# A hybrid decoder layer on eight cores: sample's row products on TensorE, output norms in pieces and folded into the gates

## The diff under test

It touches the end of the kernel in four ways. The row sums of S for the groups `G_RG`, `G_DG`, `G_O0` and `G_O1` are made by eight TensorE products each (`row_products`) and brought into SBUF by ScalarE, in place of VectorE (three groups) and of ScalarE with GpSimd (`G_O1`). The last units are put in another order: both units of S now come before the last unit of tile B. Ten of the 24 squares are taken some thirty slots earlier, one to a slot; the rest are split into four, four and six. The inverse roots move from GpSimd to VectorE, in two rounds of eleven dependent steps on columns, and the roots are no longer multiplied into the outputs but given as a scalar per head to the gates, so that one operation of 512 columns becomes four of 128. GpSimd keeps the product with the attention heads' norm weights alone.

```diff
-UNITS += [(G_O0, TILE_A), (G_O0, TILE_B), (G_O1, TILE_A), (G_O1, TILE_B), (G_O0, TILE_S), (G_O1, TILE_S)]
+UNITS += [(G_O0, TILE_A), (G_O0, TILE_B), (G_O1, TILE_A), (G_O0, TILE_S), (G_O1, TILE_S), (G_O1, TILE_B)]
...
-                   (G_R0, FIRST[G_R0] + 5 + _c), (G_D1, FIRST[G_D1] + 1 + _c), (G_R1, FIRST[G_R1] + 5 + _c),
-                   (G_RG, FIRST[G_R1] + 10 + _c if _c < 4 else SPLIT_AT[G_RG] + _c // 6),
-                   (G_DG, FIRST[G_RG] + (-1, -1, 0, 0, 2, 2, 3, 3)[_c]),
-                   (G_O0, FIRST[G_O0] + 2)):
+                   (G_R0, FIRST[G_R0] + 5 + _c), (G_D1, FIRST[G_D1] + 1 + _c), (G_R1, FIRST[G_R1] + 5 + _c)):
...
+PE_ROWS = [G_DQ, G_D0, G_RG, G_DG, G_O0, G_O1]
+PE_ROWS_AT = {0: [G_DQ], FIRST[G_D0]: [G_D0], FIRST[G_RG] + 1: [G_RG], FIRST[G_DG]: [G_DG], unit_at(G_O1, TILE_A): [G_O0, G_O1]}
...
+EARLY_SQUARES = [(0, i, h) for i in range(3) for h in range(2)] + [(1, i, h) for i in range(2) for h in range(2)]
+EARLY_SQUARES_AT = {FIRST[G_D1] + 3 + _n: _x for _n, _x in enumerate(EARLY_SQUARES)}
...
-            act.wait_ge(early_rows, g + 1)
-            act.activation(row_sum[g][:], os_bank[g][:], ACT.Copy, scale=1.0 / (P // QUADS)).then_inc(early_rows_ready, 1)
+            k = PE_ROWS.index(g)
+            act.wait_ge(early_rows, k + 1)
+            if g == G_RG:
+                act.wait_ge(z_ready, LAST_OF[G_D1] + 2)
+            if g == G_DG:
+                act.wait_ge(z_ready, LAST_OF[G_R1] + 2)
+            if g >= G_O0:
+                act.wait_ge(z_ready, LAST_OF[g - 2] + 2)
+            act.activation(row_sum[g % 2][:], os_bank[k % 2][:], ACT.Copy, scale=1.0 / (P // QUADS)).then_inc(early_rows_ready, 1)
...
-        def output_squares(kind):
-            act.wait_ge(o_kept, len(T_INDEX))
+        def output_square(kind, i, h):
+            chain.link(act.activation(aT[:, A_UNIT - P:], o_all[:, i, NH * kind + h, :], ACT.Square,
+                                      accum_out=o_ms[:, kind, NH * i + h:NH * i + h + 1]))
+        def early_square(kind, i, h):
+            act.wait_ge(av_done, T_PER_PAIR)
             if kind == 0:
-                act.wait_ge(fin_kept, 6)
+                act.wait_ge(fin_kept, 3)
             else:
-                act.wait_ge(joined, 1)
-            for i in range(3):
-                for h in range(NH):
-                    last = act.activation(p_all[:, 1, 0, 0:P], o_all[:, i, NH * kind + h, :], ACT.Square,
-                                          accum_out=o_ms[:, kind, NH * i + h:NH * i + h + 1])
-                    chain.link(last)
+                act.wait_ge(o_kept, T_PER_PAIR)
+            output_square(kind, i, h)
+        def late_squares(kind):
+            if kind == 1:
+                act.wait_ge(o_kept, len(T_INDEX))
+            else:
+                act.wait_ge(fin_kept, 5)
+            for i in range(2):
+                for h in range(2, NH):
+                    output_square(kind, i, h)
+            act.sem_inc(o_ms_ready, 1)
+        def sample_squares():
+            act.wait_ge(joined, 1)
+            act.wait_ge(fin_kept, 6)
+            for h in range(NH):
+                output_square(1, 2, h)
+            for h in range(2, NH):
+                output_square(0, 2, h)
             act.sem_inc(o_ms_ready, 1)
...
-        def last_row():
-            act.wait_ge(u_cols_ready, 1)
-            for c in range(DC):
-                n = DC * G_O1 + c
-                act.wait_ge(w_low, n + 1)
-                act.activation(raw_chunk(n), raw_chunk(n), ACT.Copy, scale=u_cols[:, c:c + 1]).then_inc(last_parts, 1)
...
+            if s in EARLY_SQUARES_AT:
+                early_square(*EARLY_SQUARES_AT[s])
+            if s == FIN_AT[1]:
+                late_squares(0)
+            if s == DIFF_NORM_AT:
+                late_squares(1)
             if s == RET_NORM_AT:
-                output_squares(0)
-            if s == DIFF_NORM_AT:
-                output_squares(1)
+                sample_squares()
...
-        def output_norms(kind):
-            pool.wait_ge(o_ms_ready, 2 - kind)
-            n = 3 * NH
-            link(pool.tensor_scalar(nt_x[:, 0:n], o_ms[:, kind, :], 1.0 / P, EPS, ALU.mult, ALU.add))
-            rsqrt_steps(pool, chain, o_rs[:, kind, :], nt_x[:, 0:n], nt_t[:, 0:n], nt_h[:, 0:n])
-            pool.sem_inc(o_rs_ready, 1)
-        def scale_outputs(kind, tiles):
+        def scale_outputs(tiles):
             for i in tiles:
-                o = o_all[:, i, NH * kind:NH * kind + NH, :]
-                last = pool.tensor_tensor(o, o, bc(o_rs[:, kind, NH * i:NH * i + NH].unsqueeze(2), [P, NH, P]), ALU.mult)
-                if kind:
-                    link(last)
-                    last = pool.tensor_tensor(o, o, bc(gout[:, 1:2, :], [P, NH, P]), ALU.mult)
-                last.then_inc((ret_scaled, diff_scaled)[kind], 1)
-        def last_row():
-            acc = row_sum[G_O1 % 2][:]
-            pool.wait_ge(z_ready, LAST_OF[G_DG] + 2)
-            for c in range(1, DC):
-                pool.wait_ge(last_parts, c + 1)
-                link(pool.tensor_tensor(acc, acc if c > 1 else raw_chunk(DC * G_O1), raw_chunk(DC * G_O1 + c), ALU.add))
-            pool.sem_inc(last_row_ready, 1)
...
-            if s == RET_NORM_AT:
-                output_norms(0)
-                scale_outputs(0, range(3))
             if s == DIFF_NORM_AT:
-                output_norms(1)
-            if s == DIFF_NORM_AT + 1:
-                scale_outputs(1, range(2))
-            if s == DIFF_NORM_AT + 2:
-                scale_outputs(1, [2])
-            if s == U_TURN_AT[2]:
-                last_row()
+                pool.wait_ge(o_ms_ready, 1)
+                scale_outputs(range(2))
+            if s == RET_NORM_AT + 1:
+                pool.wait_ge(o_ms_ready, 3)
+                scale_outputs([2])
...
+        def output_roots(tiles):
+            at, n = NH * tiles[0], NH * len(tiles)
+            dve.wait_ge(o_ms_ready, 2 if tiles[0] == 0 else 3)
+            x, t, h = (w[:, 0:2 * n].rearrange("p (k n) -> p k n", k=2) for w in (nt_x, nt_t, nt_h))
+            link(dve.tensor_scalar(x, o_ms[:, :, at:at + n], 1.0 / P, EPS, ALU.mult, ALU.add))
+            inverse_roots(o_rs[:, :, at:at + n], x, t, h)
+            for i in tiles:
+                part = o_rs[:, 1, NH * i:NH * i + NH]
+                step(dve.tensor_scalar(part, part, half_rstd[:, i:i + 1], None, ALU.mult))
+            chain.wait()
+            dve.sem_inc(roots_ready, 1)
...
-        def apply_ret(i):
-            o = heads_of(0, i)
-            dve.wait_ge(ret_scaled, i + 1)
-            dve.tensor_tensor(o, o, gates[i].rearrange("p (h e) -> p h e", h=NH), ALU.mult).then_inc(ret_applied, 1)
-        def apply_diff(i):
-            o = heads_of(1, i).rearrange("p h e -> p (h e)")
-            dve.wait_ge(gated, 3 + i + 1)
-            dve.wait_ge(diff_scaled, i + 1)
-            dve.scalar_tensor_tensor(out=o, in0=gates[3 + i], scalar=half_rstd[:, i:i + 1], in1=o, op0=ALU.mult, op1=ALU.mult
-                                     ).then_inc(diff_applied, 1)
+        def apply_gate(kind, i):
+            if kind:
+                dve.wait_ge(gated, 3 + i + 1)
+                dve.wait_ge(diff_scaled, i + 1)
+            for h in range(NH):
+                o, n = head_of(kind, i, h), NH * i + h
+                last = dve.scalar_tensor_tensor(out=o, in0=o, scalar=o_rs[:, kind, n:n + 1], in1=gates[3 * kind + i][:, h * P:(h + 1) * P],
+                                                op0=ALU.mult, op1=ALU.mult)
+            last.then_inc((ret_applied, diff_applied)[kind], 1)
...
-            if s <= RET_NORM_AT:
-                add_rows(s)
+            add_rows(s)
...
+            if s == RET_NORM_AT:
+                output_roots([0, 1])
+            if s == RET_NORM_AT + 1:
+                output_roots([2])
             if 0 <= s - RET_NORM_AT - 1 < 3:
-                apply_ret(s - RET_NORM_AT - 1)
-                add_rows(s)
+                apply_gate(0, s - RET_NORM_AT - 1)
...
-                    if g == G_O1:
-                        pe.wait_ge(last_row_ready, 1)
-                    elif g < G_RQ:
-                        pe.wait_ge(early_rows_ready, g + 1)
+                    if g in PE_ROWS:
+                        pe.wait_ge(early_rows_ready, PE_ROWS.index(g) + 1)
...
+            k, cols = PE_ROWS.index(g), u_cols if g >= G_O0 else xs_g
+            if g in (G_RG, G_DG):
+                pe.wait_ge(ot_kept[k % 2], 2)
+            if g >= G_O0:
+                pe.wait_ge(early_rows_ready, k - 1)
+                pe.wait_ge(u_cols_ready, 1)
             for c in range(DC):
                 n = DC * g + c
                 if c % 2 == 0:
                     pe.wait_ge(w_loaded[n // 2 % 8], 16 * loads_of(n // 2))
                 lanes = slice(P // QUADS * (c % QUADS), P // QUADS * (c % QUADS + 1))
-                last = pe.matmul(os_bank[g][lanes, :], bc(xs_g[:, c:c + 1], [P, P // QUADS]), raw_chunk(n),
```

(61 more changed lines are left out.)

## The program it belongs to

```python
h = rms_norm(x, norm_g)
rq, rk, rv, rg, dq, dk, dv, dg = split(h @ w_in)      # 8 groups of 512 columns
o_ret  = retention(rq, rk, rv)                        # 4 heads of 128
o_diff = diff_attend(dq, dk, dv, lam)                 # 4 heads of 128
o_ret  = rms_norm(o_ret, g_ret_out)                   # per head
o_diff = rms_norm(o_diff, g_diff_out) * (1 - lam_init)
u = concat([o_ret * silu(rg), o_diff * silu(dg)])
y = x + u @ w_out                                     # two halves of 512 columns
```

## Where the time went without the edit

| | before |
|---|---|
| time, median of 3 runs (lowest to highest) | 683.95 us (681.92 to 698.57) |
| the profiled execution | 682.02 us, span of its slowest core 680.2 us |
| spans of the eight cores | 668.9 to 680.2 us |
| busy: TensorE, VectorE, ScalarE, GpSimd | 605.6, 450.0, 340.4, 247.0 us |
| mean granted TensorE clock, by core | 0.959 to 0.972 |
| stretch 600 to 610 us: TensorE busy, granted clock | 9.23 us, 0.69 |
| stretch 610 to 620 us | 7.29 us, 0.83 |
| stretch 620 to 630 us | 7.34 us, 1.00 |
| stretch 630 to 640 us | 5.07 us, 0.85 |
| stretch 670 to 680 us | 3.78 us, 0.66 |

### One profiled run, no edit

One profiled execution on the slowest core, in us unless ns is written; L12 is line 12 of the kernel. 1 busy time (PEld: TensorE's weight loads), 2 busy tenths in 40 slices (PEclk: granted clock), 3 DMA queues, 4 the chain that ended last, 5 costly groups with the idle time before them and its releaser, 6 DMA issues.

```text
span 680.2 us, 9148 instructions; the slowest of 8 cores (668.9 to 680.2 us)
## 1 busy us (share of the span) xinstructions
PE 605.6 (89%) x2913; PEld 473.3 (70%) x2913; DVE 450.0 (66%) x830; ACT 340.4 (50%) x751; POOL 247.0 (36%) x539
## 2 busy tenths in 40 slices
PE   4869999978899988999898999979999899986695
PEld 3538778855677776787776777667787778764583
DVE  4565768887678576875465644645474668688777
ACT  4664677667444234435434544743343344667460
POOL 0047757674612111021256756661001101163224
PEclk9898999998999999999798999999999999978897
DMA  8967898544344344242346666431224221850520
GB/s 228 297 192 220 257 299 263 176 124 166 96 132 129 115 129 126 80 153 70 124 130 212 258 215 186 146 117 42 95 81 156 69 68 34 266 179 2 176 81 31
DMA packets 41100, 100.69 MB, mean 148 GB/s; under 512 B 4374, under 2 KB 18522, under 8 KB 41052
## 3 DMA queue, kind: packets, MB, share of 16 engines
q1 hardware_dynamic: 36316, 83.28, 38.3%
q0 software_dynamic: 4608, 16.78, 7.6%
q10 hardware_dynamic: 128, 0.03, 0.0%
HBM read 90.34 MB, written 9.74 MB: 147 GB/s over the span
## 4 chain that ended last, share of the span: by engine, by line
PE 33%; DVE 7%; POOL 4%; ACT 3%; issue 3%; DMA 1%; ACTq 0%; DVEq 0%; POOLq 0%
PE ps_z L1755 8%; PE ps_z L1756 7%; PE ps_z L1757 7%; PE ps_score L1829 2%; DVE sb_row_sum L1315 2%; DMA sb_sk<-cache_v,sb_page_lane 1%; ACT sb_p_all L1001 1%; PE ps_os L1867 1%; PE ps_score L1809 1%; PE ps_inner L1853 1%; PE ps_os L1915 1%; PE ps_score L1820 1%; PE ps_score L1810 1%; PE ps_turn L1840 1%; PE ps_z L1739 1%
## 5 line engine op out<-in xcount | busy, mean ns | idle before, releaser
L1755 PE MATMUL ps_z<-sb_w_hi,sb_x_hi 128*128 128x512 f32 x576 | 249.2, 433 | 18.4 <-DVE sb_x_lo L1293 12.8
L1757 PE MATMUL ps_z<-sb_w_hi,sb_x_lo 128*128 128x512 f32 x576 | 231.9, 403 | 0.0
L1756 PE MATMUL ps_z<-sb_w_lo,sb_x_hi 128*128 128x512 f32 x576 | 231.6, 402 | 0.0
L1293 DVE TENSOR_TENSOR sb_x_lo<-sb_x_raw,sb_x_hi 128x512 fp32r<-128x512 f32 x144 | 101.5, 706 | 107.7 <-ACT sb_x_hi L787 106.2
L1755 PEld LDWEIGHTS ps_z<-sb_w_hi,sb_x_hi 128*128 128x128 f32 x576 | 112.7, 196 | 54.4 <-issue 11.0
L1757 PEld LDWEIGHTS ps_z<-sb_w_hi,sb_x_lo 128*128 128x128 f32 x576 | 112.1, 195 | 26.2
L787 ACT CAST sb_x_hi<-sb_x_raw 128x512 fp32r<-128x512 f32 x144 | 89.1, 620 | 75.5 <-PE ps_z L1757 64.6
L1756 PEld LDWEIGHTS ps_z<-sb_w_lo,sb_x_hi 128*128 128x128 f32 x576 | 112.9, 196 | 19.1
L925 ACT ACTIVATE sb_p_all<-ps_score,sb_block_stats 128x1024 f32<-128x1024 f32 x24 | 26.8, 1117 | 75.1 <-DVE sb_block_stats L1437 75.1
L1208 POOL TENSOR_TENSOR sb_sk<-sb_sk,sb_turned_part 128x128 f32<-128x128 f32 x20 | 10.4, 522 | 133.0 <-DVE sb_turned_part L1419 133.0
L1208 POOL TENSOR_TENSOR sb_sk<-sb_sk,sb_z_sq 128x128 f32<-128x128 f32 x20 | 11.3, 563 | 126.2 <-DVE sb_z_sq L1419 125.8
(11 more groups left out here) (324 smaller groups left out, 1066.9 us busy)
## 6 DMA issues: line engine op xcount, KB each, us to landing
sb_x_raw<-x_turned SPq DMA_DIRECT2D x72, 512.0 KB
sb_p_all<-x_rows SPq DMA_DIRECT2D x18, 512.0 KB, 5.2
sb_w_raw<-w_all SPq DMA_DIRECT2D x14, 512.0 KB, 6.5
sb_v_d<-w_all SPq DMA_DIRECT2D x12, 512.0 KB, 6.3
sb_p_all<-w_all SPq DMA_DIRECT2D x10, 512.0 KB, 7.1
out_v<-sb_v_d SPq DMA_DIRECT2D x8, 512.0 KB
out_k<-sb_dk_buf SPq DMA_DIRECT2D x12, 256.0 KB
sb_table<-c_rope_ret SPq DMA_DIRECT2D x37, 64.0 KB, 3.6
```

The lines of the kernel that those rows point to most:

```text
L1293: dve.tensor_tensor(x_lo[n % X_RING][:], x_raw[x % 2][:, 4 * half:4 * half + 4, :], x_hi[n % X_RING][:], ALU.subtract).then_inc(x_low, 1)
L1755: pe.matmul(z[:], hi(c), w_hi[w % W_RING][:], start=(c == 0), stop=False)
L1756: pe.matmul(z[:], hi(c), w_lo[w % W_RING][:], start=False, stop=False)
L1757: last = pe.matmul(z[:], lo(c), w_hi[w % W_RING][:], start=False, stop=(c == DC - 1))
```

## Expected

No single engine was full at the kernel's end; a chain of waits across engines bound it. About 5.5 us up to the first transpose plus 2.3 in the tail made 7.8 of 683: 675 us, 668 to 681 in 8 of 10 cases.

## Measured

The edit saved 1.1% of the run time.

| | before | after |
|---|---|---|
| median of 6 runs (lowest to highest) | 684.83 us (680.47 to 698.72) | 676.15 us (674.01 to 690.68) |
| ratio, undisturbed runs alone | | 0.9889, 95% interval 0.9849 to 0.9930 |
| span of the profiled execution's slowest core | 680.2 us | 674.7 us |
| spans of the eight cores | 668.9 to 680.2 us | 662.8 to 674.7 us |

The change takes 1.1% off, about 7.6 us of 683.

What follows compares the result with a forecast made beforehand.

Steps and rivals of the forecast that it cites:

- Ahead of the gates: Before the gates: eight of twelve squares leave a block ending at 601 us and VectorE drops row sums; 2.5 us gain.
- The state update: Sample's state update, stretched while GpSimd scales outputs (two scalings in 2.21 us); GpSimd has less to do, about 2 us gain.
- The second block of squares: Twelve squares ending at 626.3 us, before the first transpose, become six; no gain of its own was stated.
- The roots on VectorE: Before the first transpose: 5 us of GpSimd roots become two VectorE rounds of some thirteen steps, about 3 us each.
- The net gain up to the first transpose: All changes up to the first transpose, which waits 4.93 us till 637.72: about 5.5 us net gain.
- The tail: From the projection's second unit's end (657.4 us): last tile unit moves behind the sample's; 20.7 us against 23, gain 2.3.
- The chance of a slower kernel: VectorE's dependent roots delay gates and low parts, 8 us of TensorE products fall on its path: 687 us; over 2% slower 0.03.

## Review

### Why the forecast time was right, and two of its steps were not

The main cause: VectorE ended last on the way to the first transpose of the gated outputs, and the sample's row sums of the two gate groups left it. With these sums alone put back on VectorE, the kernel's end came 4.8 us later, counted from a common point 84 us ahead of the end (TensorE's product for the third last key tile), out of a gain of 7.56 us; TensorE makes the same sums in 1.9 us a group and had the room. Undoing the tail alone (order of the last units, row sums of the output projection) cost 2.1 us, taking all squares late 1.7. The three add to 8.6 against 7.56, so they overlap with each other and with what the change made worse. What it is worth to give the roots to the gates as scalars was not tested apart.

- The time: 675 us was forecast, 676.15 was measured. The sum of gains was 7.8 us forecast and 7.56 in the traces.
- Ahead of the gates, 2.5 us were counted, for eight squares less on ScalarE and for row sums less on VectorE. The last key tile's product came 13.92 us behind the common point before and 11.43 after: 2.5. It was mostly the row sums: put back on VectorE they returned 2.0 us of it, the squares put back 0.3, and 0.9 on the cores at full clock. That the number was met is in part luck: TensorE's clock there was mostly at its lower level on all eight cores before (granted 0.50 to 0.58 from 11 to 16 us behind the common point), and on four after (0.50 to 0.56 from 8.5 to 11 us; the product at 12.2 us on these, at 10.65 on the others).
- The state update, stretched while GpSimd scales outputs, was counted as 2 us of gain of its own. This step failed. The update did shrink, from 3.83 to 0.98 us, but TensorE has row products to finish there: the sample's product with the state starts 3.2 us after the update's end. With GpSimd work put beside it, the update went to 2.30 us and the sample's product came no later (23.19 us against 23.59). Only with the row sums back on VectorE did the same GpSimd work delay it (25.75 against 25.01) and the first transpose (49.67 against 47.69). The mechanism exists, and in this kernel the change has slack for it.
- The second block of squares was seen rightly: with all squares late the first transpose came 2.2 us later.
- The roots on VectorE were counted as 3 us for each of two rounds. They took 3.4 us (621.65 to 625.09, one step of 1.17 us beside a GpSimd product among them) and 2.25 (627.95 to 630.20), on the chain. Moving just them to GpSimd, where they took 6.5 and 5.0 us, brought the end 2.6 us earlier, so this part of the change takes back a quarter of what the rest gives (7.56 and 2.6 us). The page "Perfetto Trace Analysis" of the Trainium skill, section "Optimizing Scalar/DVE Operations", says that moving work between VectorE and GpSimd may not help, as they share a read port; here the measurement decides, and it helped.
- The net gain up to the first transpose was 5.5 us forecast, 6.3 measured. Then 1.2 were lost up to the second addition. This is the second step that failed: the forecast put nothing there. VectorE's single gate operations of 0.68 and 0.75 us are now four short ones of 1.13 each time, it is busy for 16 us of that stretch instead of 14.5, and on seven of the eight cores TensorE waits 1.8 us for it instead of 0.6 to 0.9. What share of the 1.2 us this makes beside the lower clock was not separated. The net figure of 5.1 is thus near for reasons that partly cancel: a credit for the state update too many, nothing for this loss, and too little for the row sums in the gates.
- The tail was sized at 20.7 us from the second addition against 23; measured 20.36 against 22.81. Its terms hold: row products 3.7 us, and of the removed row sums only TensorE's last wait of 5.25 us had not been hidden under the tiles' units.

The chance of a slower kernel rested on the two rounds of roots and on 8 us of added products on TensorE. The first is real but smaller than what VectorE got rid of; the second fell into TensorE's idle time.

### What to carry to other kernels

Where one engine's queue ends last in a stage, count what leaves that queue there, and test each part of a change by putting it back alone: here a change that gained 7.6 us holds a part, the inverse roots on VectorE, that costs 2.6. A stretched operation is a gain only if nothing else ends after it once it is short; look at what its consumer does meanwhile. Compare stages from a common point in each trace, as the cores of one execution came to the end of this kernel some 11 us apart while the distances to the first transpose agreed to within 0.6 us before the change. And look at the granted clock of each core there before taking a mean: after the change the same distance was 42.1 or 43.7 us, by the clock.

### What the runs showed of the hardware

- The same work at the same distance ran at two clocks on different cores of one execution. All eight cores of the changed kernel start the products of the third last key tile's values 8.53 us behind the common point (TensorE's product for that key tile, of 48 columns a head). On four of them most matmuls of the next 3 us take 0.63 us in place of 0.39, and the last key tile's product comes at about 12.2 us instead of 10.65. The gap stays to the end: the last addition is done at 82.2 to 82.3 us on the four, at 80.2 to 80.8 on the others. Core 1 and core 2 from the common point on, in stretches of 8.5 and 2.5 us (start and end, length, busy us of PE, PEld, DVE, ACT, POOL, then the granted clock):

```profile
589.64:598.14 8.50, 6.96 (x35) 5.19 (x33) 8.30 (x20) 8.03 (x21) 3.46 (x4) 1.00 0.68 257
598.14:600.64 2.50, 2.46 (x9) 2.27 (x10) 2.50 (x3) 1.70 (x6) 2.28 (x3) 0.51 0.00 0
```

```profile
585.75:594.25 8.50, 6.95 (x35) 5.18 (x33) 8.31 (x20) 8.02 (x21) 3.46 (x4) 1.00 0.58 224
594.25:596.75 2.50, 2.47 (x16) 2.21 (x17) 2.50 (x3) 2.21 (x8) 2.27 (x3) 1.00 0.00 0
```

  TensorE was busy for 6.96 and 6.95 us ahead of it, at full clock on both; then core 1 stood at the lower of the two levels (1.2 of 2.4 GHz), core 2 at the upper. Why one core was held back and not the other stays open.
- The lower clock does not by itself make the 1.2 us lost behind the first transpose. From the first transpose to the second addition, core 0 of the kernel before, core 1 and core 3 of the changed kernel:

```profile
637.72:657.43 19.71, 18.81 (x89) 15.34 (x90) 14.51 (x22) 9.71 (x15) 0.00 (x0) 0.93 0.54 190
```

```profile
633.37:654.30 20.93, 19.09 (x89) 15.51 (x90) 16.09 (x34) 9.71 (x15) 0.00 (x0) 0.92 0.29 108
622.03:642.46 20.43, 17.70 (x89) 14.09 (x90) 15.99 (x34) 9.72 (x15) 0.00 (x0) 1.00 0.23 83
```

  The granted clock was much the same before the change (0.91 to 0.93 on all cores) as after it (0.92 on seven of eight). Core 3, at full clock throughout, still took 20.43 us: TensorE waited 1.84 us for VectorE there and another 0.88 later. How the loss divides between VectorE and where in the stretch the lower clock falls was not separated.
- GpSimd beside VectorE: a scaling of 128 columns takes 0.22 us alone. In the kernel before, and with GpSimd products of 256 columns put beside the state update, it stood beside a running GpSimd product:

```profile
612.02 1.62 POOL L1225 TENSOR_TENSOR sb_o_all<-sb_o_all,sb_packed 128x512 f32<-128x512 f32 x1
612.52 1.20 DVE L1520 TENSOR_SCALAR sb_state_s<-sb_state_s 128x128 f32<-128x128 f32 x1
```

```profile
601.87 1.06 POOL L1289 TENSOR_TENSOR sb_scores<-sb_scores,sb_packed 128x256 f32<-128x256 f32 x1
602.37 0.65 DVE L1533 TENSOR_SCALAR sb_state_s<-sb_state_s 128x128 f32<-128x128 f32 x1
```

  In both it is done about 0.1 us after that product's end (613.72 after 613.64, 603.02 after 602.93), however long it had to stand. "SBUF — State Buffer" of the Trainium skill, section "SBUF: two separate sides", says that the two share a port pair as an exclusive lock: GpSimd's instruction, or a VectorE operation in a two-port mode or with two inputs in SBUF (this only against a GpSimd instruction that reads SBUF), holds it to its end if it starts first, and the other waits. Both figures agree with a wait for the rest of a running instruction.
